# Odd-layer weight splits moved from VectorE to GpSimd, and a new chunk schedule for the first output projection, in a two-layer diffusion backbone

## What was changed

Two things. In the last pair of the even layer, the output projection's chunks are cut anew: 52 channel blocks of four tiles instead of 48 of three are worked off between the steps, and the splits of weights and of y are spread over other steps. In the odd layer, all 48 subtractions `split_lo` go from VectorE to GpSimd, in a program of its own that waits only for the high part; the memset of `ones` goes there too, and ScalarE's `split_hi` of chunk `GW0` moves from the end of a block into the next one, behind the second evacuation.

```diff
-OUT_CHUNKS = {9: (0, 0, 4), 10: (0, 4, 8), 11: (0, 8, 12), 12: (0, 12, YC), 13: (1, 0, 5), 14: (1, 5, 10), 15: (1, 10, YC),
-              16: (2, 0, 4), 17: (2, 4, 8), 18: (2, 8, 12), 19: (2, 12, YC)}
-OUT_BEGUN = 3
+OUT_CHUNKS = {9: (0, 0, 6), 10: (0, 6, 11), 11: (0, 11, YC), 12: (1, 0, 5), 13: (1, 5, 11), 14: (1, 11, YC),
+              15: (2, 0, 5), 16: (2, 5, 9), 17: (2, 9, 13), 18: (2, 13, YC), 19: (3, 0, 4)}
+OUT_BEGUN = 4
...
 # scalar, last pair: within(s)
-                if s == 8:
+                if s == 9:
                     out_w_hi(3)
-                elif s == 9:
-                    out_w_hi(4)
                 elif s == 10:
+                    out_y_hi(0, 0, 1)
                     out_w_hi(5)
                 elif s == 11:
                     out_w_hi(7)
+                elif s == 12:
+                    out_y_hi(1, 1, 1)
...
 # scalar, last pair: behind(s)
                 elif s == 7:
                     out_w_hi(1)
+                elif s == 8:
                     out_w_hi(2)
-                elif s == 8:
                     act.wait_ge(ya_done, i + 3)
                     store_conv(act, i, LAT // 2, LAT)
                     store_conv(act, i, LAT, TOK)
                 elif s == 9:
-                    out_y_hi(0, 0, 1)
+                    out_w_hi(4)
...
                 elif s == 12:
                     copy_gate_row(0)
-                    out_y_hi(1, 1, 1)
...
 # vector, last pair: within(s)
-                if s == 8:
+                if s == 9:
                     out_w_lo(2)
-                elif s == 9:
-                    out_w_lo(4)
+                    out_w_lo(3)
                 elif s == 10:
                     out_y_lo(0, 0, 1)
                     out_w_lo(5)
                 elif s == 11:
-                    out_w_lo(6)
                     out_w_lo(7)
                 elif s == 12:
-                    out_y_lo(1, 1, 0)
-                elif s == 13:
                     out_y_lo(1, 1, 1)
...
 # vector, last pair: behind(s), and what is now ahead of the output
                 if s == 7:
                     out_w_lo(1)
-                elif s == 8:
-                    out_w_lo(3)
+                elif s == 9:
+                    out_w_lo(4)
+                elif s == 10:
+                    out_w_lo(6)
+                elif s == 11:
+                    out_y_lo(1, 1, 0)
...
 # tensor, behind the last pair
             def projection():
 
+                out_products(OUT_BEGUN - 1, OUT_CHUNKS[STEPS - 1][2], YC)
                 for t in range(OUT_BEGUN, NT):
...
 # odd layer
+        @block.gpsimd
+        def _(pool):
+            def split_lo(g, slot):
+                pool.wait_ge(w_hi, g + 1)
+                nc.gpsimd.tensor_tensor(wlo[:, slot, :], wraw[:, slot, :], whi[:, slot, :].bitcast(F32),
+                                        ALU.subtract).then_inc(w_lo, 1)
+
+            def body(n, last):
+                for j in range(X0 if last else X0 + 1):
+                    split_lo(chunk(n, j), (1 + j) % 3)
+
+            def prologue():
+                nc.gpsimd.memset(ones[:], 1.0).then_inc(ones_set, 1)
+                split_lo(0, 0)
+
+            run(pool, prologue, body)
...
 # scalar: prologue, body and its end
-                split_hi(0, GW0)
 
             def body(n, last):
-                for g in range(1, NG):
-                    evacuate(n, X1, g)
+                evacuate(n, X1, 1)
+                split_hi(n, GW0)
+                evacuate(n, X1, 2)
...
                 if not last:
                     evacuate(n + 1, X1, 0)
                     x_hi(n, 0)
-                    split_hi(n + 1, GW0)
...
 # vector: split_lo and its calls go
-                recur(n, 0, link, lambda: split_lo(n, GW1))
+                recur(n, 0, link)
...
-                    recur(n, 1, link, lambda: (silu_z(n, Z1, 1), split_lo(n, X0)))
+                    recur(n, 1, link, lambda: silu_z(n, Z1, 1))
                     recur(n, 2, link)
-                    split_lo(n + 1, X1)
...
-                    recur(n, 3, link, lambda: split_lo(n + 1, Z0))
+                    recur(n, 3, link)
                 if not last:
                     columns_of(n + 1)
-                    split_lo(n + 1, GW0)
                     conv(n + 1, 1, 2 * n + 3, link)
```

More of the change, by code:

```diff
@@ L2114, in conv @@
                 ins.then_inc(conv_done, 1)
[L2116 to L2121, removed]
             def x_low(n, mm):
@@ L2175, in prologue @@
                 first = Link(dve, dve_first)
-                nc.vector.memset(ones[:], 1.0).then_inc(ones_set, 1)
-                split_lo(-1, X0)
                 for q in (slice(0, 1), slice(LAT + 1, CTX_COL + 1), slice(CTX_COL + CTX + 1, QCOLS + 4)):
@@ L2208, in prologue @@
                 dve.sem_inc(y_done, 1)
-                split_lo(0, X1)
                 conv(-1, 0, 0, first)
                 x_low(-1, 0)
-                split_lo(0, Z0)
-                split_lo(0, GW0)
                 conv(0, 1, 1, first)
@@ L2221, in body @@
                 silu_z(n, Z0, 1)
-                split_lo(n, Z1)
-                recur(n, 0, link, lambda: split_lo(n, GW1))
+                recur(n, 0, link)
                 silu_z(n, Z1, 0)
```

## The program it belongs to

```python
# even layer: 8192 columns in, 2048 out of the mixers
z = u_lat @ w_in
y_a = z[..., OFF_AB:OFF_AC] * _dwconv(z[..., OFF_AC:OFF_AX] * z[..., OFF_AX:OFF_AG], w_conv, CONV_K // 2)
y_a = y_a * jax.nn.silu(z[..., OFF_AG:OFF_Q])
...
y_b = _neighbourhood_attention(q, k, v, k_c, v_c, rpb) * jax.nn.silu(z[..., OFF_BG:E_IN])
y_lat = jnp.concatenate([y_a, y_b], axis=-1) @ w_out
...
# odd layer: 2048 recurrent channels in 8 blocks of 256
x_l = _dwconv(z[..., :W_RNN], conv_w, left) + conv_b
...
a_l, b_l = _rglru_coeffs(x_l, w_ra, b_ra, w_ri, b_ri, lam)
_, y_l = _bidir_scan(a_l, b_l, h_ctx_T)
y_lat = (y_l.astype(u_lat.dtype) * jax.nn.silu(z[..., W_RNN:])) @ w_out
```

## Baseline

| | before |
|---|---|
| median of 3 runs | 2306.29 us (2304.38 to 2307.31) |
| profiled execution, its own time | 2307.31 us |
| its span in the profile | 2305.5 us |
| TensorE (PE) busy | 2237.9 us, 97% |
| VectorE (DVE) busy | 1517.3 us, 66% |
| ScalarE (ACT) busy | 1172.0 us, 51% |
| GpSimd (POOL) busy | 350.4 us, 15%, none of it behind the even layer |
| mean granted TensorE clock | 0.992 of full speed |

### Profiler output for the unedited kernel

One profiled execution on the slowest core, in us unless ns is written; L12 is line 12 of the kernel. 1 busy time (PEld: TensorE's weight loads), 2 busy tenths in 40 slices (PEclk: granted clock), 3 DMA queues, 4 the chain that ended last, 5 costly groups with the idle time before them and its releaser, 6 DMA issues. The chain is left out here.

```text
span 2305.5 us, 33487 instructions
## 1 busy us (share of the span) xinstructions
PE 2237.9 (97%) x11996; PEld 1906.2 (83%) x11996; DVE 1517.3 (66%) x2440; ACT 1172.0 (51%) x1712; POOL 350.4 (15%) x238
## 2 busy tenths in 40 slices
PE   6999999999999999999998999799999999999998
PEld 4788888888888888888887888688888888887787
DVE  4576575765757757567558436658677867777755
ACT  4534534445344453444426334348876887678311
POOL 0232231322323323223131030000000000000000
PEclk9999999999999999999999999899999999999999
DMA  7111212111112211122115666211111111113521
GB/s 295 37 55 52 67 59 68 55 52 57 59 35 72 70 66 55 39 68 62 65 36 162 189 190 177 82 46 55 51 60 55 55 48 63 55 55 128 211 81 64
DMA packets 146665, 187.50 MB, mean 81 GB/s; under 512 B 50520, under 2 KB 109144, under 8 KB 143448
## 3 DMA queue, kind: packets, MB, share of 16 engines
q1 hardware_dynamic: 138888, 166.67, 22.7%
q10 hardware_dynamic: 7632, 18.88, 2.2%
HBM read 155.62 MB, written 29.88 MB: 80 GB/s over the span
## 5 line engine op out<-in xcount | busy, mean ns | idle before, releaser
L1397 PE MATMUL ps<-u_hi,w_hi 128*128 128x512 f32 (+1 forms) x1464 | 532.9, 364 | 0.0
L1397 PE MATMUL ps<-u_hi,w_lo 128*128 128x512 f32 (+1 forms) x1464 | 519.1, 355 | 0.0
L1397 PE MATMUL ps<-u_lo,w_hi 128*128 128x512 f32 (+1 forms) x1464 | 518.1, 354 | 0.0
L1397 PEld LDWEIGHTS ps<-u_hi,w_lo 128*128 128x128 f32 x1464 | 276.3, 189 | 39.9
L1397 PEld LDWEIGHTS ps<-u_lo,w_hi 128*128 128x128 f32 x1464 | 277.1, 189 | 35.0
L1397 PEld LDWEIGHTS ps<-u_hi,w_hi 128*128 128x128 f32 x1464 | 276.7, 189 | 35.4
L739 ACT ACTIVATE probs<-probs,neg_max 128x640 f32<-128x640 f32 (+1 forms) x160 | 122.8, 768 | 242.8 <-DVE neg_max L1084 242.8
L2338 PE MATMUL ps<-u_hi,o_w_hi 128*128 128x512 f32 (+1 forms) x640 | 237.6, 371 | 8.1 <-DVE o_w_lo L2120 8.1
L2338 PE MATMUL ps<-u_lo,o_w_hi 128*128 128x512 f32 (+1 forms) x640 | 236.5, 370 | 0.0
L2338 PE MATMUL ps<-u_hi,o_w_lo 128*128 128x512 f32 (+1 forms) x640 | 236.4, 369 | 0.0
L1103 DVE TENSOR_TENSOR pv_low<-ps,pv_low 64x256 f32<-64x256 f32 x160 | 66.7, 417 | 227.9 <-ACT pv_low L750 226.5
(11 more groups left out here) (247 smaller groups left out, 4503.9 us busy)
## 6 DMA issues: line engine op xcount, KB each, us to landing
w_stage<-in_w_even SPq DMA_DIRECT2D x63, 512.0 KB, 3.8
o_w_raw<-in_w_odd SPq DMA_DIRECT2D x48, 512.0 KB, 3.7
ada_piece<-in_w_ada SPq DMA_DIRECT2D x20, 1024.0 KB, 5.8
y_raw<-y_scratch SPq DMA_DIRECT2D x40, 512.0 KB, 6.0
wout_raw<-in_w_out SPq DMA_DIRECT2D x16, 512.0 KB, 5.7
y_scratch<-h_backward SPq DMA_DIRECT2D x16, 512.0 KB, 3.5
final_w_raw<-in_w_out SPq DMA_DIRECT2D x8, 1024.0 KB, 11.2
final_y_raw<-y_scratch SPq DMA_DIRECT2D x15, 512.0 KB, 4.7
```

The lines of the kernel that those rows point to most:

```text
L1397: last = nc.tensor.matmul(ps[:, bank(j, g), 0:t - f], w[:, slot, c * P:(c + 1) * P], x[:, c, f:t], start=(c == 0 and n == 0), stop=(c == K ...
```

## On the chip

The kernel now needs 1.2% more time.

The changed kernel is slower: median 2333.67 us (2332.01 to 2337.26) against 2306.05 us (2304.38 to 2307.31), ratio 1.012, 95% interval 1.0105 to 1.0137, so +27.6 us. The profiled execution spans 2334.3 us, 28.8 us more than before.

The account below looks back on a forecast made before the run. TensorE was taken to set the time, busy all 400 us from 1600 to 2000 in the odd layer's loop. The terms 1.2 - 1.1 - 0.5 + 1.3 - 0.5 = +0.4 us counted as no change: 2306.0 us, range 2301.5 to 2310.0.

Parts of the forecast that it names:

- Moving the 48 subtractions off VectorE frees an engine that nobody waits for: Odd layer's loop: TensorE is busy all 400 us, VectorE 302, so moving the splits to GpSimd changes nothing there.
- The strongest way to a slower end: Odd layer's loop: GpSimd's splits come late, TensorE waits about 1 us in each of seven blocks, 2313 us; slower 0.15.
- The layer's start costs 1.2 us more: Start of odd layer: TensorE's 8.1 us wait ends with the first split, 2.40 us on GpSimd instead of 1.23: +1.2 us.
- The last pair of the even layer comes out near zero: Even layer's last pair: -1.1 us from the moved copy, -0.5 from finer chunks, +1.3 for tile 1's rows wanted at step 12.
- The first copy leaves step 8: Even layer's last pair: ScalarE's weight copy leaves, sparing about 1.1 of the 3.10 us wait for y; the 2.15 us stay.
- A shorter pause there also spares the slow stretch behind it: Even layer, step 8 or 9: a shorter pause also spares the slow stretch behind it, about 3 us, 2302 us; faster 0.22.
- The last odd block gains 0.5 us: Last odd block: VectorE has 2.4 us less to do but waits for a transfer there, so -0.5 us.

## Review

### Why the prediction was wrong

No change (2306.0 us, 2301.5 to 2310.0) was forecast, and 2333.67 us were measured, 27.6 us more than before. There are two separate causes. In the odd layer GpSimd's subtractions hold up operations of VectorE: +16.7 us with this part alone. In the last pair of the even layer the larger chunks want operands that are not split yet: +12.5 us with that part alone. Both large terms were missing from the sum.

**Moving the 48 subtractions off VectorE frees an engine that nobody waits for, and the loop gains and loses nothing. This step failed, and it holds the larger half of the loss.** The odd layer's part alone took 2321.60 us against 2304.86, +16.7 us: about 1.3 us at the layer's start and the rest in its loop. The cause is that a GpSimd subtraction, which reads SBUF, and a VectorE operation of certain kinds exclude each other. Whichever starts second is held nearly until the first ends. When it met a GpSimd subtraction, VectorE's `lru_root` (an elementwise product for the recurrence's coefficients) took 3.57 us instead of 1.50, the addition of the two streams 3.25 instead of 1.22, the first tap of the convolution 2.63 instead of 0.95. VectorE's busy time went up by 7 us although 58.3 us of work had left it.

The holds cost time because they fall on VectorE's chain from a block's third scan over the convolution to `x_lo`, the low part of x, which TensorE's gate products need. Before the change it just kept up: TensorE never waited. From the start of that scan to the end of `x_lo` it took 31.7 us before (1815.17 to 1846.88) and 34.9 us after (1834.79 to 1869.71), and a block then took 79.36 us instead of 77.06 (start to start of the same operation). An estimate of the chain's old slack from these: 3.2 - 2.3 = 0.9 us. "TensorE busy 400 of 400 us" showed that no chain was late. It didn't show by how much.

Three runs settle it. 42 useless GpSimd additions over 128x1024 elements (1.89 us at the shortest, where a subtraction takes 2.39), added to the kernel before, for which nothing in the loop waits, cost 19.4 us (2324.77 against 2305.34). Taking the three subtractions in that stretch back to VectorE, and leaving the other three of each block on GpSimd, gives 2306.40 us, ratio 1.0004 (0.9994 to 1.0014), with VectorE's `lru_root` back at 1.50 us throughout. And the moved ScalarE copy is innocent: with it put back, all subtractions on GpSimd and the even layer as before, the kernel took 2321.54 us.

The Trainium skill, page "SBUF — State Buffer", section "Who interferes with whom", has this rule: VectorE and GpSimd share one pair of SBUF ports, and a VectorE instruction with two SBUF inputs, or one in a two-port mode (copies and `tensor_scalar` can be), and a GpSimd instruction that reads SBUF fully block each other, whichever starts second. The trace agrees: an operation with two SBUF inputs took 3.57 instead of 1.50 us, a `tensor_scalar` 2.63 instead of 0.95 us; and a VectorE operation of 0.68 us with one input in PSUM, which started at 1818.27 beside a GpSimd subtraction of 2.41 us from 1818.26, was not held at all. The same pair stands in each of the seven blocks from 1580 to 2057 us, each time with 0.68 us.

**The strongest way to a slower end, that GpSimd's subtractions come late and TensorE waits about 1 us in each of seven blocks (2313 us): right in the symptom, wrong in the mechanism.** TensorE waited some 1.5 us per block (6.7 + 3.9 us over seven blocks), but never for GpSimd inside the loop: for VectorE's `x_lo`, and for ScalarE's evacuation of `conv_in`. Its only wait for a GpSimd subtraction stood at the layer's start. Counted from start to start of the products, a block lost more than these idle times, 2.3 us.

**The layer's start costs 1.2 us more: right.** In the traces the wait went from 8.1 to 9.4 us.

**The last pair of the even layer comes out near zero, from -1.1, -0.5 and +1.3 us. This step failed too: +12.5 us** (2317.33 against 2304.86 us with that part alone). The sum had priced one operand wanted too early, tile 1's y in step 12, at 1.3 us; that wait measured 2.27. For the rest it took the chunks as finer and gave them 0.5 us of gain, but the first three are larger: 6, 5 and 5 channel blocks instead of 4. They want operands too early in the steps 9, 10 and 11 as well, and these waits, 1.55, 4.06 and 2.19 us, were not looked for. In each of the three the product needs an operand that is split within the same step, behind attention work on VectorE and ScalarE; tile 1's y is split at the end of step 11. The largest wait is for half of y, which the chunk of step 10 now reaches, where it was first wanted in step 11. With the chunks of before and the splits in their new steps, the kernel took 2306.45 us, ratio 1.0006 (0.9997 to 1.0016): the loss needs the new chunks. How much of it would remain with new chunks and the splits in their old steps was not measured.

TensorE's waits in the stretch account for +7.8 us (7.2 before, 15.0 after, from 1190 to 1300 us). The rest of the 12.1 us between the traces is not split up fully. Some 0.8 us stand ahead of the changed steps and are scatter between traces. A part is a lower clock after the pauses: 0.50 of full speed (1.2 GHz) from 1242 to 1247 us, behind the wait of 4.06 us. The kernel before has such a stretch too, 0.53 from 1225 to 1236 us, behind its wait of 3.10 us. From 1220 to 1260 us both have 0.87 on average; from 1260 to 1300 us it is 1.00 before and 0.96 after.

**The first copy leaves step 8, so 1.1 us of the 3.10 us wait for y goes, and the 2.15 us wait before it stays: half right.** The wait for y went to 2.53 us, so 0.6 us. The other was 0.38 us after the change. But it was no fixed quantity: in three other kernels with this part as before it measured 0.96, 1.09 and 1.60 us, and in a fourth there was none. The wait for y varied there too, from 3.17 to 3.67 us. One trace was read as if it were the kernel.

**A shorter pause there also spares the slow stretch behind it, 2302 us: the stretch did go, and the time did not.** With old chunks and new split steps the granted clock was 1.00 from 1200 to 1300 us instead of 0.95, and the kernel still took 2306.45 us: TensorE waited longer in front of the weighing (the attention steps' products of the probabilities with V) instead, 9.3 us in all against 8.1, for VectorE's part of the attention steps.

**The last odd block gains 0.5 us: not found.** Its waits of 1.7, 1.6 and 1.4 us are the same in both traces, and so are the 208.8 us from the last projection product of the odd layer to the end.

### What to carry to other kernels

- Before moving work from VectorE to GpSimd, look on VectorE's timeline for what runs at the moment the work will start, whether it reads two operands from SBUF, and whether it lies on a chain with little slack. Here 24 subtractions cost about nothing (2306.40 against 2305.34 us) and 48 cost 16.7 us.
- A TensorE that never waits says nothing of how close the other chains are behind it. Measure the distance from each chain's last link to the product that needs it.
- Where products are packed into the pauses of another computation, check for each chunk the step in which its last operand is made, not only that of its first. Here chunks of 6, 5 and 5 blocks instead of 4 each reached an operand made in the same step, and waited 1.55, 4.06 and 2.19 us for it.

### What the runs showed of the hardware that was not expected

- VectorE operations of these kinds and GpSimd's subtractions exclude each other for nearly whole instructions, in both directions: a GpSimd subtraction took 4.43 us instead of 2.4 when it began during a VectorE scan (two SBUF inputs), a VectorE operation of 1.50 us took 3.57 when it met a GpSimd subtraction of 2.52, and a copy of 128x20 elements on VectorE took 2.32 us instead of 0.15 when it met a GpSimd subtraction (in the kernel with only the odd layer's subtractions moved and ScalarE's copy put back). In the page this looks like slower VectorE operations: for `lru_root` a mean that rises (1496 to 1950 ns) while the median stays (1496 and 1497 ns) and only the longest grow (1500 to 3574 ns).
- The reported length of an operation contains the time for which it was held, so VectorE's busy time (1517.3 to 1524.5 us) didn't show that work had left it.
